# State-space scan of a hybrid decoder: the steps of a chunk in another order, and two GpSimd operations on VectorE

## The edit

`steps()` yields the steps in a new order. The first two masks of the next chunk come in the last two half-groups of this one. The state update is cut into decay, four adds and two casts that lie between the half-groups, with two copies of the bf16 state (`Hb_l`), and its matmuls use `p_st` alone. `Lt` has three buffers and `Mt` four. Gate, square, var, norm, turn and copy come apart. The product with `dsk_b` ("times") and the gate go from GpSimd to VectorE, and GpSimd has nothing left in this stage. Left out below are the lines that only rename a buffer or an index.

```diff
-                Hb = sb(es, "Hb", [128, 2048], BF16)
+                Hb_l = sbs(es, 2, "Hb", [128, 2048], BF16)
...
-                Lt_l = sbs(es, 2, "Lt", [128, 512])
-                Mt_l = sbs(es, 3, "Mt", [128, 4, 128], BF16)
+                Lt_l = sbs(es, 3, "Lt", [128, 512])
+                Mt_l = sbs(es, 4, "Mt", [128, 4, 128], BF16)
...
                 def steps():
-
                     yield "open", 0, 0
+                    yield "weigh", 0, 0
+                    yield "mask", 0, 0
+                    yield "mask", 0, 1
                     for j in range(NOT):
-                        yield "mask", j, 0
-                        yield "mask", j, 1
+                        last = j == NOT - 1
                         for u in range(8):
                             if u + 2 < 8:
                                 yield "mask", j, u + 2
+                            elif not last:
+                                yield "mask", j + 1, u - 6
                             yield "y", j, u
-                            if u == 3 and j + 1 < NOT:
-                                yield "open", j + 1, 0
-                            if j >= 1 and u in (0, 2, 4, 6):
-                                yield ("gate", "var", "norm", "turn")[u // 2], j - 1, 0
-                        if j < NOT - 1:
-                            yield "state", j, 0
-                    for what in ("gate", "var", "norm", "turn"):
+                            if u == 0 and j >= 2:
+                                yield "copy", j - 2, 1
+                            if u == 0 and j >= 1:
+                                yield "skip", j - 1, 0
+                            if u == 1 and j >= 1:
+                                yield "gate", j - 1, 0
+                            if u == 2:
+                                if not last:
+                                    yield "decay", j, 0
+                                if j >= 1:
+                                    yield "square", j - 1, 0
+                            if 3 <= u <= 6 and not last:
+                                yield "state", j, u - 3
+                            if u == 3:
+                                if not last:
+                                    yield "open", j + 1, 0
+                                if j >= 1:
+                                    yield "var", j - 1, 0
+                            if u == 4 and j >= 1:
+                                yield "norm", j - 1, 0
+                            if u == 5:
+                                if not last:
+                                    yield "cast", j, 0
+                                if j >= 1:
+                                    yield "turn", j - 1, 0
+                            if u == 6:
+                                if j >= 1:
+                                    yield "copy", j - 1, 0
+                                if not last:
+                                    yield "weigh", j + 1, 0
+                            if u == 7:
+                                if not last:
+                                    yield "cast", j, 1
+                                if j >= 1:
+                                    yield "turn", j - 1, 1
+                                yield "times", j, 0
+                    yield "copy", NOT - 2, 1
+                    for what in ("skip", "gate", "square", "var", "norm"):
                         yield what, NOT - 1, 0
+                    for grp in range(2):
+                        yield "turn", NOT - 1, grp
+                        yield "copy", NOT - 1, grp
...
                             if hf == 1:
-                                if g == 0:
-                                    if j >= 1:
-                                        pe.wait_ge(*h_add.at(4 * j))
-                                        pe.wait_ge(*hb_done.at(j))
-                                else:
+                                if j >= 1 and g % 2 == 0:
+                                    pe.wait_ge(*hb_done.at(2 * j - 1 + g // 2))
+                                if 4 * j + g >= 1:
                                     pe.wait_ge(*tg_d.at(8 * (4 * j + g)))
-                                pe.matmul(p_yo, cfm[j % 2][:, g, :], Hb[:, g * 512:(g + 1) * 512]).then_inc(*yo_mm.up())
+                                pe.matmul(p_yo, cfm[j % 2][:, g, :], Hb_l[j % 2][:, g * 512:(g + 1) * 512]).then_inc(*yo_mm.up())
                         if what == "state":
-                            pe.wait_ge(*xw_d.at(j + 1))
-                            pst = [p_st, p_yo]
-                            pe.wait_ge(*tg_d.at(32 * j + 32))
-                            for g in range(4):
-                                if g >= 2:
-                                    pe.wait_ge(*h_add.at(4 * j + g - 1))
-                                elif j >= 1:
-                                    pe.wait_ge(*h_add.at(4 * j))
-                                pe.matmul(pst[g % 2], xsb[j % 3][:, 2048 + g * 128:2048 + (g + 1) * 128], xw_l[j % 2][:, g * 512:(g + 1) * 512]).then_inc(*st_mm.up())
+                            if u == 0:
+                                pe.wait_ge(*xw_d.at(j + 1))
+                            if 4 * j + u >= 1:
+                                pe.wait_ge(*h_add.at(4 * j + u))
+                            pe.matmul(p_st, xsb[j % 3][:, 2048 + u * 128:2048 + (u + 1) * 128], xw_l[j % 2][:, u * 512:(u + 1) * 512]).then_inc(*st_mm.up())
...
-                            if n >= 2:
-                                act.wait_ge(*mt_d.at(n - 1))
-                            act.activation(Lt_l[n % 2], p_seg[n % 2], AF.Exp).then_inc(*lt_d.up())
+                            if n >= 3:
+                                act.wait_ge(*mt_d.at(n - 2))
+                            act.activation(Lt_l[n % 3], p_seg[n % 2], AF.Exp).then_inc(*lt_d.up())
...
-                        if what == "state":
-                            act.wait_ge(*h_add.at(4 * j + 4))
+                        if what == "cast":
+                            half = slice(u * 1024, (u + 1) * 1024)
+                            act.wait_ge(*h_add.at(4 * j + 2 * u + 2))
                             if j == 0:
-                                act.activation(H, H, AF.Identity, scale=flag).then_inc(*h_flag.up())
+                                act.activation(H[:, half], H[:, half], AF.Identity, scale=flag).then_inc(*h_flag.up())
                                 act.wait_ge(*h_flag.now())
-                            act.wait_ge(*yo_mm.at(4 * j + 4))
-                            act.copy(Hb, H).then_inc(*hb_done.up())
-                        if what == "gate":
+                            if j >= 1 and u == 0:
+                                act.wait_ge(*yo_mm.at(4 * j))
+                            act.copy(Hb_l[(j + 1) % 2][:, half], H[:, half]).then_inc(*hb_done.up())
+                        if what == "square":
                             act.wait_ge(*y_gate.at(j + 1))
                             if j >= 1:
...
+                        if what == "copy":
+                            if j >= 2 and u == 0:
                                 act.wait_ge(*y_st[j % 2].at(j // 2))
-                            for grp in range(2):
-                                act.wait_ge(*yt_mm.at(2 * j + grp + 1))
-                                act.copy(ynT[j % 2][:, grp * 8:(grp + 1) * 8, :], p_t.rearrange("p (k t) -> p k t", k=8)).then_inc(*yt_d.up())
+                            act.wait_ge(*yt_mm.at(2 * j + u + 1))
+                            act.copy(ynT[j % 2][:, u * 8:(u + 1) * 8, :], p_t.rearrange("p (k t) -> p k t", k=8)).then_inc(*yt_d.up())
...
-                        if what == "open":
+                        if what == "weigh":
                             dve.wait_ge(*xs_ld[j % 3].at(j // 3 + 1))
                             if j >= 2:
                                 dve.wait_ge(*st_mm.at(4 * (j - 1)))
...
+                        if what == "decay":
+                            if j >= 1:
+                                dve.wait_ge(*hb_done.at(2 * j))
+                            dve.tensor_tensor(H3, H3, BL(cdec[:, j, :], 2, [128, 32, 64]), ALU.mult).then_inc(*h_dec.up())
                         if what == "state":
-                            H3 = H.rearrange("p (h d) -> p h d", h=32)
-                            if j >= 1:
-                                dve.wait_ge(*hb_done.at(j))
-                            dve.tensor_tensor(H3, H3, BL(cdec[:, j, :], 2, [128, 32, 64]), ALU.mult).then_inc(*h_dec.up())
-                            dve.wait_ge(*h_dec.now())
-                            for g in range(4):
-                                Hg = H[:, g * 512:(g + 1) * 512]
-                                dve.wait_ge(*st_mm.at(4 * j + g + 1))
-                                dve.tensor_tensor(Hg, Hg, (p_st, p_yo)[g % 2], ALU.add).then_inc(*h_add.up())
-                        if what == "gate":
-                            yacc = yacc_l[j % 2]
```

(70 more changed lines are left out.)

## What the kernel has to compute

```python
# q = 128 tokens a chunk, 4 groups of 8 heads, head width 64, state width 128
seg = a_cs[:, :, :, None] - a_cs[:, :, None, :]
decay = jnp.exp(jnp.where(causal, seg, -jnp.inf))
cb = jnp.einsum('bclgn,bcsgn->bclsg', Cm, Bm)
y_diag = jnp.einsum('bclsgr,bcsgrp->bclgrp', cb[..., None] * decay, xdt)
states = jnp.einsum('bcsgn,bcsgrp->bcgrpn', Bm, xdt * decay_end[..., None])
def step(hs, inp):
    st, dec = inp
    return dec[..., None, None] * hs + st, hs
y_off = jnp.einsum('bclgn,bcgrpn->bclgrp', Cm, prev) * jnp.exp(a_cs)[..., None]
y = y_diag + y_off
...
y = y + d_skip[:, None] * xs
y = rms_norm(y * jax.nn.silu(z), ssm_norm_g)
```

## Where the time went without the edit

| | |
|---|---|
| median of three runs | 4123.2 us (4122.15 to 4328.11) |
| profiled execution: its own time, and its span | 4125.8 us, 4124.3 us |
| spans of the eight cores | 4079.5 to 4124.3 us |
| granted TensorE clock, mean of a core | 0.817 to 0.823 |
| busy share of the span: PE, DVE, ACT, POOL | 77%, 43%, 36%, 19% |
| POOL L2021: 17 gates, all own chunks | 76.4 us busy, 4493 ns each |

### Profiler output for the unedited kernel

The page is one execution under the profiler, slowest core; times in us unless marked ns, Lnnn a source line. Parts: engine busy times, 40 slices in busy tenths (PEclk is TensorE's granted clock), DMA queues, the critical chain, the costliest instruction groups (busy, mean ns, idle before and its releaser), DMA issues.

```text
span 4124.3 us, 55852 instructions; the slowest of 8 cores (4079.5 to 4124.3 us)
## 1 busy us (share of the span) xinstructions
PE 3195.9 (77%) x19592; PEld 1672.4 (41%) x19592; DVE 1761.8 (43%) x1960; ACT 1484.1 (36%) x2533; POOL 790.9 (19%) x676
## 2 busy tenths in 40 slices
PE   3496999999944444442799979799999686579999
PEld 1243444444422222221466644344444354334444
DVE  3643444555565454551466642244422244312222
ACT  2522555555534444442366643211112112321111
POOL 2531000000011212211000005411035312531113
PEclk7598999999976656665555559899999898789999
DMA  8475334444252222225944334467522911256422
GB/s 200 134 239 126 93 90 111 102 98 116 90 163 74 62 73 51 71 54 131 217 149 149 126 101 158 100 125 142 108 99 92 190 58 58 97 77 76 43 77 97
DMA packets 431328, 455.20 MB, mean 110 GB/s; under 512 B 246504, under 2 KB 361200, under 8 KB 424272
## 3 DMA queue, kind: packets, MB, share of 16 engines
q1 hardware_dynamic: 280304, 351.23, 27.2%
q0 software_dynamic: 138448, 86.28, 15.3%
q10 hardware_dynamic: 12304, 14.12, 1.2%
HBM read 378.40 MB, written 142.59 MB: 126 GB/s over the span
## 4 chain that ended last, share of the span: by engine, by line
PE 62%; DVE 9%; DMA 9%; issue 7%; ACT 7%; POOL 3%; ACTq 1%; SPq 1%; POOLq 0%; DVEq 0%
PE pf2a_u L1435 8%; PE pgu_u L552 7%; PE pgu_u L706 7%; PE pgu_u L547 7%; PE pf2d_u L1453 7%; PE pf_u L2547 4%; DMA mw_u<-ada_w 3%; PE pf2d_u L1448 2%; ACT tmpg_u L1938 2%; POOL yacc_u L2021 2%; PE pcv_u L906 2%; PE pfc_u L867 2%; PE p_o_u L2320 2%; DVE n0t_u L367 1%; PE p_s_u L2283 1%
## 5 line engine op out<-in xcount | busy, mean ns | idle before, releaser
L1435 PE MATMUL pf2a_u<-hT_u,Wc_u 128*128 128x512 bf16 x1536 | 364.9, 381 | 19.6 <-DMA Wc_u<-hy_w_in 19.6
L547 PE MATMUL pgu_u<-hTn_u,Wgu_u 128*128 128x512 bf16 (+1 forms) x1584 | 345.0, 360 | 20.7 <-DMA Wgu_u<-ffn_w_up 20.7
L552 PE MATMUL pgu_u<-hTn_u,Wgu_u 128*128 128x512 bf16 (+1 forms) x1584 | 344.3, 359 | 7.6 <-DVE hid_u L601 7.6
L1562 DVE SCALAR_TENSOR_TENSOR acc_u<-raw_u,cw_u,acc_u 128x2048 f32<-128x2048 f32 x144 | 338.6, 2351 | 15.0
L706 PE MATMUL pgu_u<-Wd_u,hid_u 128*128 128x512 bf16 (+1 forms) x1452 | 319.6, 382 | 0.9 <-DVE hid_u L601 0.9
L1453 PE MATMUL pf2d_u<-hT_u,Wq_u 128*128 128x512 bf16 (+1 forms) x1472 | 305.9, 354 | 4.2 <-DMA Wq_u<-hy_w_in 4.2
L570 ACT ACTIVATE sgl_u<-pgu_u 128x512 f32<-128x512 f32 (+1 forms) x198 | 109.4, 553 | 525.5 <-PE pgu_u L547 501.9
L2416 DVE TENSOR_TENSOR Pbl_u<-Ptl_u,Eh_u 128x1024 bf16<-128x1024 f32 (+1 forms) x208 | 232.0, 1139 | 110.8 <-ACT Ptl_u L2358 108.4
L601 DVE TENSOR_TENSOR hid_u<-sgl_u,pgu_u 128x512 bf16<-128x512 f32 (+1 forms) x198 | 123.6, 629 | 333.9 <-PE pgu_u L552 315.3
L2358 ACT ACTIVATE Ptl_u<-p_s_u 128x1024 f32<-128x1024 f32 (+2 forms) x224 | 201.4, 912 | 151.3 <-PE p_s_u L2283 62.0
L1558 DVE TENSOR_SCALAR acc_u<-raw_u,cw_u,cbv_u 128x2048 f32<-128x2048 f32 x48 | 65.4, 1363 | 382.1 <-ACT xc_u L1522 240.4
(11 more groups left out here) (306 smaller groups left out, 5527.2 us busy)
## 6 DMA issues: line engine op xcount, KB each, us to landing
xt_u<-xe SPq DMA_DIRECT2D x48, 512.0 KB, 4.4
X<-xt_u SPq DMA_DIRECT2D x48, 512.0 KB, 2.7
mw_u<-ada_w SPq DMA_DIRECT2D x48, 512.0 KB, 4.9
XSB<-stg_u SPq DMA_DIRECT2D x80, 256.0 KB, 3.4
ZS<-zst_u SPq DMA_DIRECT2D x17, 1024.0 KB, 6.4
ztl_u<-ZS SPq DMA_DIRECT2D x17, 1024.0 KB, 10.1
mw_u<-ada_w POOLq DMA_DIRECT2D x32, 512.0 KB, 5.9
xt_u<-X SPq DMA_DIRECT2D x32, 512.0 KB, 4.0
```

The costliest lines, as they stand in the source:

```text
L547: m = pe.matmul(pgu[2 * (a % 3)][:, 0:n], Wgu[ft % RW][:, 0, k, :], hT[:, k, c0:c0 + n], start=(k == 0), stop=(k == 7))
L552: m = pe.matmul(pgu[2 * (a % 3) + 1][:, 0:n], Wgu[ft % RW][:, 1, k, :], hT[:, k, c0:c0 + n], start=(k == 0), stop=(k == 7))
L1435: m = pe.matmul(pf[r % 3], Wc[cbk % 2][:, k, ci * 128:(ci + 1) * 128], hT[:, k, tt * 512:(tt + 1) * 512], start=(k == 0), stop=(k == 7))
L1562: dve.scalar_tensor_tensor(acc[hv], rw[:, kk + o:kk + o + 2048], cw[:, ct * 4 + kk:ct * 4 + kk + 1], acc[hv], ALU.mult, ALU.add).then_inc( ...
```

## Forecast, written ahead of the run

The prediction took a ring of waits to bound the own chunks before and VectorE after: 24.5 busy + 1.5 gaps + 3 waits = 29.0 us, 9.5 less per chunk, 161 over 17; 4123 - 161 = 3962 us, range 3925 to 4030.

## Timing with the edit

The kernel now needs 4.4% less time.

The changed kernel takes 3941.6 us (median of four runs) where the kernel before took 4123.2 us; the ratio is 0.9558, with a 95% interval of 0.9535 to 0.9581. That is 182 us less, or 10.7 us for each of the 17 own chunks. The prediction was 3962 us.

A forecast was written before the change was run, and what follows sets the result against it.

The forecast's parts named there:

- A ring of waits bounds the stage, not a full engine: Own chunks before: no engine full; per chunk ScalarE waits 8.0 us for GpSimd's gate, VectorE 11.6 and 6.2 us.
- VectorE becomes the bound: Own chunks after the change: VectorE, 19.9 us busy plus two operations of 2.28 us, sets the chunk at 24.5 us busy.
- The chunk's length: Own chunk after: 24.5 us VectorE busy, 1.5 us gaps between 23 instructions, 3 us waiting for scaled tiles, 29.0 us.
- 9.5 us less per chunk, times 17: Own chunks: each falls from 38.5 to 29.0 us; over 17 chunks 161 us, all on the path.
- GpSimd's two operations go, 3.74 and 4.49 us, and VectorE gets two of 2.28 us: Own chunks: GpSimd loses operations of 3.74 and 4.49 us; VectorE gains two of 2.28 us each, added to its busy time.
- The square follows a gate that ended a group earlier: ScalarE's square in each own chunk: its gate would have ended a group before, against 8.0 us of waiting per chunk.
- The slow side: VectorE's waits stay whole: Own chunks: step order keeps VectorE's 17.8 us of waits, giving 43.8 us per chunk, 4213 us; chance of slower 0.04.

## Review

### Why the prediction was right, and where its sum was off

**The main cause.** The time came down because steps that wait for one another were set apart in the common list, and VectorE's own operations put between a request and the use of its answer, so that VectorE, which does its steps in order, mostly stopped waiting. In one chunk of each trace its waits fell from 19.9 us of 39.9 (the bracketed waits of that chunk added up) to 4.0 us of 27.3. With the move of GpSimd's two operations to VectorE alone, in the old order, the kernel took 4083.4 us against 4123.2 before and 3941.6 after: about 40 of the 182 us. With the new order alone, both operations left on GpSimd, it took 3959.6 us: 164 of the 182. Putting back the norm's old distances alone gave 4040.6 us, so they are worth 99 us; putting back the masks' start and the state's block alone gave 4006.0 us, so they are worth 64 us. The two overlap by some 20 us. The buffers that were added stayed in both of these kernels, and what they are worth alone wasn't tested.

**A ring of waits bounds the stage, not a full engine.** Right. Before, no engine was busy much over half of a chunk of 38.5 us, and the largest waits of VectorE in a chunk (7.57, 5.25 and 2.78 us) were each for ScalarE, which had itself just stood waiting for 7.98, for 4.18 and 1.25, and for 6.19 us.

**VectorE becomes the bound.** Right in the main. With 16 of VectorE's 17 products with `dsk_b` left out the kernel took 3906.9 us, 35 us less, where 16 times the 2.2 us that such an operation takes up in the row is 35. In the traces the sixteen distances from norm to norm account for 27 of these, 1.7 us each, so VectorE's work sets most of a chunk and not quite all: it still waits 4.0 of 27.3 us.

**The chunk's length: 24.5 us busy, 1.5 us of gaps, 3 us of waits, 29.0 us in all.** This sum was 1.7 us too high: a full chunk, the median distance from norm to norm on VectorE, took 27.3 us. The term that was mis-sized is the gaps. VectorE's instructions leave next to none: a tile operation of 0.68 us is followed by the next 0.60 us after its start, and one of 2.28 us by the next after 2.20. Their recorded durations overlap, so the 23 instructions of the chunk looked at, 24.9 us when added up, take 27.34 - 3.96 = 23.4 us, not 24.5 + 1.5 = 26.0. Part of the 24.5 was no work either: before, a mask product took 0.75 us on average and not 0.69, 0.5 us per chunk, because one of the eight stood still while GpSimd worked (1.25 us in the chunk looked at). The waits, on the other hand, were 3.96 us and not 3, and not where they had been put: only 0.87 us were for a scaled tile; 1.36 us were for the exponential behind the reciprocal root of the norm's variance, and 1.73 us for one whose exponents TensorE makes after the transposition.

**9.5 us less per chunk, times 17.** Both factors missed, to opposite sides. The full chunk before took 39.2 us and not 38.5, so 11.9 us were won per full chunk. But 17 full chunks would then give 202 us, and 182 were measured: the chunks at the end won less, and the last distance fell only from 19.8 to 17.5 us. That 161 came within 21 us of 182 is in part luck, since one error made up for some of the other.

**GpSimd's two operations go, 3.74 and 4.49 us, and VectorE gets two of 2.28 us.** The figures were right, but this trade was seen only as load taken on by a VectorE with time to spare. It was better than that. With the new order and both operations left on GpSimd the kernel took 3959.6 us, though VectorE had two operations fewer per chunk: while GpSimd ran, a mask product took 4.40 us in place of 0.69 and the decay 5.71 us in place of 2.28. With the product alone on GpSimd the kernel took 3951.6 us, where a VectorE relieved of 2.2 us per chunk would have given about 3904. Before the change this cost little, about 0.5 us per chunk, because VectorE mostly had nothing to do while GpSimd worked.

**The square follows a gate that ended a group earlier.** It didn't. The gate ended at 1484.46 us and the square started at 1484.60, after ScalarE had stood still for 4.83 us. That this cost VectorE no 7.57 us any more has another reason: behind the gate VectorE had a mask product whose exponential was ready, and then the state's decay, 2.28 us, and these cover the square. With the decay moved back behind the chunk a wait of 2.27 us appeared in its place.

**The slow side: VectorE's waits stay whole.** It didn't come about: 5.25 us before the last tile addition and 7.57 us behind the skip went to nothing. Only the small waits stayed: 0.87 us before the tile addition behind the square, and 1.36 us behind the reciprocal root of the norm's variance, where the kernel before waited 1.37.

### What to carry to other kernels

When several engines walk one list of steps in order, place a step that another engine must answer so far ahead of the answer's use that the steps between take as long as the answer, and look at the bottleneck's timeline for the brackets that remain; the share of busy time doesn't show them. Before moving work from a nearly full VectorE to GpSimd, look at what VectorE does meanwhile: here a product of 2.28 us moved off it won nothing, as an operation on data in SBUF stood still for 2.8 us beside it. Judge a chunk by its median length, not by the stage divided by the number of chunks. A variant with the work left out (here the product made once) is a cheap way to learn whether an engine is the bound.

### What the runs showed of the hardware

In these traces a VectorE operation with both inputs in SBUF stood still while GpSimd's tensor operation ran, to its end: in the kernel with the product on GpSimd, a gate that started at 1459.61 us, under a GpSimd operation that ended at 1462.58, ended at 1464.72, 2.14 us after that. With product and gate on GpSimd, an addition with one input in PSUM ran under the gate in 0.68 us, its usual time. The same is in the trace of the kernel before:

```profile
1509.69 3.62 POOL L2018 TENSOR_TENSOR tmp_u<-xsb_u,dsk_b_u 128x2048 f32<-128x2048 bf16 x1
```

GpSimd ends at 1513.31, and VectorE's mask product that started at 1512.60 took 1.25 us in place of 0.69, to 1513.85. The profile counts such a stop as busy time. The Trainium skill, "SBUF — State Buffer", section "SBUF: two separate sides", calls the pair of ports that the two engines share "an exclusive lock, not a bandwidth split", taken against GpSimd by VectorE operations with two inputs in SBUF; the 5.11 and 5.71 us in place of 2.28 agree. The Trainium skill, "Perfetto Trace Analysis", section "Optimizing Scalar/DVE Operations", says that moving operations between these two engines might not help, because of that port; the 3951.6 us with the product on GpSimd against 3941.6 us agree, in that nothing was won.

VectorE instructions that follow each other directly start before the last one's recorded end: 0.60 us apart at 0.68 us each, and 2.20 us apart at 2.28. Here, adding up durations overstates a full VectorE by about 0.08 us per instruction.
